# Attention in units of two heads, cross attention with a bank per head, and a layer norm beside other matrices

## The diff under test

The causal attention goes in eight units of two heads, with four sets of buffers and four pairs of PSUM banks, in rounds: in one round the engines do the scores of one unit, the transposes of the unit two before, and the values of the one three before. Scores are only computed for blocks up to the diagonal (128 keys for the first 128 queries, 256 for the others), and only the diagonal blocks are masked. Queries, keys and values are read where the projections left them, and the output goes from PSUM into the high and low parts directly. The first two units begin beside the value projection.

In cross attention each head has a PSUM bank of its own. The scores of the first three heads are issued between the slabs of the query projection, and the softmax goes head by head. The layer norm ahead of it is cut into steps that are issued beside the eight slabs of the memory's keys and values. The load of the memory and its rounding are moved ahead, beside the last matrix of the first mixer. A matrix that follows another one waits, by `behind_of`, for one result of that matrix and not for all. In many other places the helper `after` with one label is written out as the wait that it makes; these lines are left out.

```diff
             if r >= L.depth:
                 pe.wait_ge(*m.at(f"{L.name}.out{r - L.depth}"))
+            elif L.behind_of:
+                pe.wait_ge(*m.at(f"{L.behind_of}.out{r}"))
...
+def act_slot(k, L, j, ops):
+    for part in range(PARTS):
+        act_piece(k, PARTS * ahead(k, L.first + j) + part)
+        next(ops, None)
+    in_turn(ops)
...
+    def act(self, beside=None):
...
+            if beside and j == 1:
+                beside()
...
 class CrossAttention:
...
+        self.MK = Linear(k, f"{nm}.mk", M_MK[layer], feature(mem.Mx, T), T, ready=["mem.lo"], behind_of=source)
+        self.MV = Linear(k, f"{nm}.mv", M_MV[layer], feature(mem.Mx, T), T, kind="tokens", behind_of=f"{nm}.mk")
+        self.XQ = Linear(k, f"{nm}.xq", M_XQ[layer], feature(split, T), T, ready=norm.ready, behind_of=f"{nm}.mv")
+        self.slots = [(L, j) for L in (self.MK, self.MV) for j in range(4)]
...
-        pe_linear(k, self.MK)
-        pe_linear(k, self.MV)
-        pe_linear(k, self.XQ)
-        after(k, pe, f"{nm}.xq.out3")
...
+        for slot, (L, j) in enumerate(self.slots):
+            pe_slab(k, L, j)
+            if slot == 0:
+                for g in range(self.norm.done_behind, 4):
+                    self.norm.pe_mean(g)
+            if slot in (1, 2):
+                self.norm.pe_var(2 * slot - 2)
+                self.norm.pe_var(2 * slot - 1)
+        for j in range(4):
+            pe_slab(k, self.XQ, j)
+            if j:
+                self.pe_scores(j - 1)
+        m.name(f"{nm}.xq.multiplied", "piece_used")
+        self.pe_turn(0)
+        self.pe_scores(3)
+        self.pe_turn(1)
+        self.pe_values(0)
+        self.pe_values(1)
+        for h in (2, 3):
+            self.pe_turn(h)
+            self.pe_values(h)
+    def pe_scores(self, h):
+        k, m, pe, nm = self.k, self.k.m, self.k.pe, self.nm
+        after(k, pe, f"{nm}.xq.out{h}", f"{self.norm.name}.std")
+        for qt in range(2):
+            for t in (2 * h, 2 * h + 1):
+                ins = pe.matmul(k.bank(4 + h, qt * T, T), self.Q[:, t * T + qt * P:t * T + qt * P + P], self.mem.Kall[:, t * T:(t + 1) * T],
+                                start=t == 2 * h, stop=t == 2 * h + 1)
+        ins.then_inc(*m.up("att_pe", f"{nm}.s{h}"))
...
+        for slot, (L, j) in enumerate(self.slots):
+            ops = self.act_norm(slot)
+            for part in range(PARTS):
+                act_piece(k, PARTS * (L.first + j + 1) + part)
+                next(ops, None)
+            in_turn(ops)
+            act.wait_ge(m.sem("piece_used"), L.last_piece(j))
+            (take_k, take_v)[slot // 4](j, L.result(j))
...
+        for j in range(4):
+            act_slot(k, self.XQ, j, self.act_beside(j))
+            act.wait_ge(m.sem("piece_used"), self.XQ.last_piece(j))
+            take_q(j, self.XQ.result(j))
+        self.act_turn(0)
+        in_turn(self.act_exp(2))
+        self.act_turn(1)
+        self.act_high(0)
+        in_turn(self.act_exp(3))
+        self.act_high(1)
+        for h in (2, 3):
+            self.act_turn(h)
+            self.act_high(h)
...
+    def act_norm(self, slot):
+        norm = self.norm
+        if slot in (1, 2):
+            for u in (2 * slot - 2, 2 * slot - 1):
+                norm.act_square(u)
+                yield
+        if slot == 3:
+            norm.act_root()
+            yield
+        if slot >= 4:
+            for t in (2 * slot - 8, 2 * slot - 7):
+                norm.act_high(t)
+                yield
+                norm.act_out(t)
+                yield
...
+        for slot, (L, j) in enumerate(self.slots):
+            ops = self.dve_norm(slot)
+            for part in range(PARTS):
+                dve_piece(k, PARTS * (L.first + j + 1) + part)
+                next(ops, None)
+            in_turn(ops)
...
+        for j in range(4):
+            dve_slot(k, self.XQ, j, self.dve_beside(j))
+        self.dve_divide(1)
+        self.dve_max(2)
+        self.dve_divide(2)
+        self.dve_low(0)
+        self.dve_max(3)
+        self.dve_low(1)
+        self.dve_divide(3)
+        self.dve_low(2)
+        self.dve_low(3)
...
 class Moba:
...
-        self.Qs, self.Ks, self.Vs = k.new("q_heads", 2 * T), k.new("k_heads", 2 * T), k.new("v_heads", 4 * P)
-        self.S, self.PT, self.st = k.new("probs", 8 * T), k.new("probs_t", 8 * T), k.new("stats", 16)
+        self.S, self.PT = ([k.new(f"{n}{i}", 2 * self.W) for i in range(4)] for n in ("probs", "probs_t"))
...
+    def bank(self, i):
+        return (4, 6, 0, 2)[i % 4]
...
+        for j in range(4):
+            pe_slab(k, self.LV, j)
+            if j in (1, 2):
+                self.pe_scores(j - 1)
+        m.name("mo.v.multiplied", "piece_used")
+        self.rounds(self.pe_round)
+    def pe_round(self, r):
+        if 0 <= r - 3 < 8:
+            self.pe_values(r - 3)
+        if 0 <= r - 2 < 8:
+            self.pe_turn(r - 2)
+        if r < 8:
+            self.pe_scores(r)
+    def pe_scores(self, i):
+        k, m, pe = self.k, self.k.m, self.k.pe
+        after(k, pe, f"mo.q.out{i // 2}", f"mo.k.out{i // 2}")
+        if i > 3:
+            pe.wait_ge(*m.at(f"mo{i - 4}.lo"))
+        elif i > 1:
+            pe.wait_ge(*m.at("mo.v.out3"))
+        for qt in range(2):
+            for e in range(2):
+                p_ = slice(64 * e, 64 * e + 64)
+                ins = pe.matmul(k.bank(self.bank(i) + e, qt * P, P + qt * P), self.Q[p_, i * T + qt * P:i * T + qt * P + P],
+                                self.K[p_, i * T:i * T + P + qt * P], start=True, stop=True)
+        ins.then_inc(*m.up("att_pe", f"mo{i}.s"))
+    def pe_turn(self, i):
+        k, m, pe = self.k, self.k.m, self.k.pe
+        after(k, pe, f"mo{i}.pr0", f"mo{i}.pr1")
+        for e in range(2):
+            for b in range(3):
+                ins = pe.transpose(k.bank(self.bank(i) + e, b * P, P), self.S[i % 4][:, e * self.W + b * P:e * self.W + b * P + P], k.cc("ident"))
+        ins.then_inc(*m.up("att_pe", f"mo{i}.pt_p"))
+    def pe_values(self, i):
+        k, m, pe = self.k, self.k.m, self.k.pe
+        after(k, pe, f"mo{i}.pt", "mo.v.out3")
+        pt = self.PT[i % 4]
+        for kt in range(2):
+            for e in range(2):
+                p_, d = slice(64 * e, 64 * e + 64), kt * D + i * P + 64 * e
+                ins = pe.matmul(k.psum[p_, self.bank(i), kt * P:T], self.Vt[:, d:d + 64], pt[:, e * self.W + kt * T:e * self.W + T + kt * P],
+                                start=kt == 0, stop=kt == 1)
+        ins.then_inc(*m.up("att_pe", f"mo{i}.o_p"))
...
+    def act_round(self, r):
+        if 0 <= r - 2 < 8:
+            self.act_turn(r - 2)
+        if r < 8:
+            in_turn(self.act_exp(r))
+        if 0 <= r - 3 < 8:
+            self.act_high(r - 3)
+    def act_exp(self, i):
+        k, m, act = self.k, self.k.m, self.k.act
+        act.wait_ge(*m.at(f"mo{i}.mx"))
+        for qt in range(2):
+            for e in range(2):
+                o, w = qt * P, P + qt * P
+                ins = act.activation(self.S[i % 4][:, e * self.W + o:e * self.W + o + w], k.bank(self.bank(i) + e, o, w), ACT.Exp, scale=HD ** -0.5,
+                                     bias=self.maxima(i, qt)[:, e:e + 1], accum_out=self.sums(i, qt)[:, e:e + 1])
+            ins.then_inc(*m.up("att_act", f"mo{i}.e{qt}"))
+            yield
+    def act_turn(self, i):
+        k, m, act = self.k, self.k.m, self.k.act
+        act.wait_ge(*m.at(f"mo{i}.pt_p"))
+        act.activation(tiles(self.PT[i % 4][:, :], self.W), self.scores(i), ACT.Copy).then_inc(*m.up("att_act", f"mo{i}.pt"))
+    def act_high(self, i):
+        k, m, act = self.k, self.k.m, self.k.act
+        after(k, act, f"mo{i}.o_p", "mo.v.multiplied")
+        act.activation(at(self.split.hi, i, T), k.bank(self.bank(i), 0, T), ACT.Copy).then_inc(*m.up("att_act", f"mo{i}.hi"))
...
+        for j in range(4):
+            dve_slot(k, self.LV, j, self.dve_beside(j))
...
+    def dve_round(self, r):
+        if r < 8:
+            self.dve_max(r)
+        if 0 <= r - 1 < 8:
+            self.dve_divide(r - 1)
+        if 0 <= r - 3 < 8:
+            self.dve_low(r - 3)
+    def dve_max(self, i):
+        k, m, dve = self.k, self.k.m, self.k.dve
+        after(k, dve, f"mo{i}.s", "load.causal")
+        s = self.scores(i)
+        diagonal = s.rearrange("p e (b n) -> p e b n", n=P)[:, :, 0:3:2, :]
+        mask = self.am[:, 0:P].rearrange("p (e b n) -> p e b n", e=1, b=1).broadcast_to([P, 2, 2, P])
+        dve.tensor_tensor(diagonal, diagonal, mask, ALU.add).then_inc(*m.up("att_dve"))
+        dve.wait_ge(*m.prev("att_dve"))
+        for qt in range(2):
+            dve.tensor_reduce(self.maxima(i, qt), s[:, :, qt * P:P + 2 * qt * P], AX.X, ALU.max).then_inc(*m.up("att_dve"))
+        dve.wait_ge(*m.prev("att_dve"))
+        mx = self.st[:, 8 * i:8 * i + 4]
+        dve.tensor_scalar(mx, mx, -HD ** -0.5, None, ALU.mult).then_inc(*m.up("att_dve", f"mo{i}.mx"))
+    def dve_divide(self, i):
```

(95 more changed lines are left out.)

557 lines of the change are left out of this document (254 added, 303 removed).

## The computation

```python
# layer 1 mixer: q, k, v of 16 heads x 64
s_own = jnp.einsum("bhqd,bhtd->bhqt", qb, k_own).astype(F32) * scale
s_own = jnp.where(k_pos[None, :] <= q_pos[:, None], s_own, -jnp.inf)
p = jax.nn.softmax(jnp.concatenate([s_sel, s_own], axis=-1), axis=-1)
...
mix = _moba_attention(q.reshape(hs), k.reshape(hs), v.reshape(hs)) @ odd_w_out[j]
x = _layer_norm(DEEPNORM_ALPHA * x + mix, ln_mix_g[layer], ln_mix_b[layer])
# both layers: 4 heads x 256 on the memory
q = (x @ wq).reshape(bsz, s, XATTN_HEADS, XATTN_HEAD_DIM)
k, v = jnp.split(mem @ wkv, 2, axis=-1)
sc = jnp.einsum("bshd,bmhd->bhsm", q, k).astype(F32) * XATTN_HEAD_DIM ** -0.5
p = jax.nn.softmax(sc, axis=-1).astype(v.dtype)
o = jnp.einsum("bhsm,bmhd->bshd", p, v).reshape(bsz, s, D_MODEL)
xa = o @ wo
```

## The kernel as it stood

| What | Value |
|---|---|
| Median of three runs (lowest, highest) | 2765.54 us (2761.8, 2766.94) |
| Profiled execution: its time, its span | 2767.81 us, 2766.2 us |
| TensorE (PE) busy, share of the span | 2462.5 us, 89% |
| VectorE (DVE) busy | 1481.0 us, 54% |
| ScalarE (ACT) busy | 1167.5 us, 42% |
| Chain that ended last, by engine | PE 80%, DVE 13%, ACT 5%, DMA 1% |
| Of it on the line of the weight matmuls (L355) | 63% |
| Mean granted clock of TensorE | 0.947 of full speed |

### Profiler output for the unedited kernel

How to read it: one execution, slowest core, us unless ns; L and a number is a source line. 1 busy time by engine, 2 the same in 40 slices (tenths; PEclk the granted TensorE clock), 3 DMA queues, 4 the chain that set the end, 5 groups by cost and what they waited for, 6 DMA issues and landing times.

```text
span 2766.2 us, 39122 instructions
## 1 busy us (share of the span) xinstructions
PE 2462.5 (89%) x16588; PEld 2179.9 (79%) x16588; DVE 1481.0 (54%) x2464; ACT 1167.5 (42%) x2153; POOL 78.4 (3%) x56
## 2 busy tenths in 40 slices
PE   8978999878899886888997997899999899877999
PEld 8967888778799885878996754687787689867999
DVE  7775444554565544545655897533333522444665
ACT  5543222444455554544544344332232432433554
POOL 0012222000000000000000000000000000000000
PEclk9989999989999997999998998999999899988999
DMA  6313555334254440332543210122322222402444
GB/s 243 141 73 136 181 180 183 138 117 143 90 185 161 163 153 0 122 137 108 184 146 129 77 46 0 61 95 70 104 95 72 98 100 98 168 0 93 162 170 141
DMA packets 49310, 329.37 MB, mean 119 GB/s; under 512 B 5360, under 2 KB 6512, under 8 KB 15344
## 3 DMA queue, kind: packets, MB, share of 16 engines
q1 hardware_dynamic: 46944, 320.19, 32.5%
q10 hardware_dynamic: 2192, 6.69, 0.7%
HBM read 325.80 MB, written 1.05 MB: 118 GB/s over the span
## 4 chain that ended last, share of the span: by engine, by line
PE 80%; DVE 13%; ACT 5%; issue 1%; DMA 1%; SPq 0%; ACTq 0%; DVEq 0%
PE psum L355 63%; DVE conv L2044 3%; PE psum L1444 2%; PE psum L879 2%; PE psum L1107 2%; PE psum L1096 1%; PE psum L1104 1%; PE psum L2134 1%; DVE norm_tiles L1531 1%; DVE rstd L1523 1%; ACT piece_hi L321 1%; PE psum L1435 1%; DVE piece_lo L343 1%; DVE modulated_lo L1548 1%; ACT x L1510 1%
## 5 line engine op out<-in xcount | busy, mean ns | idle before, releaser
L343 DVE TENSOR_TENSOR piece_lo<-ring,piece_hi 128x512 fp32r<-128x512 f32 (+1 forms) x1100 | 715.2, 653 | 855.3 <-ACT piece_hi L321 842.1
L321 ACT ACTIVATE piece_hi<-ring 128x512 fp32r<-128x512 f32 (+1 forms) x1100 | 656.9, 600 | 981.7 <-PE psum L355 969.3
L355 PE MATMUL psum<-modulated_hi,piece_hi 128*128 128x512 f32 (+1 forms) x1152 | 403.4, 350 | 46.8 <-DVE modulated_lo L1548 32.2
L355 PE MATMUL psum<-x_hi,piece_hi 128*128 128x256 f32 x1392 | 400.0, 287 | 28.0 <-DVE x_lo L1548 12.2
L355 PE MATMUL psum<-modulated_lo,piece_hi 128*128 128x512 f32 (+1 forms) x1152 | 397.6, 345 | 0.0
L355 PE MATMUL psum<-modulated_hi,piece_lo 128*128 128x512 f32 (+1 forms) x1152 | 397.1, 345 | 0.0
L355 PE MATMUL psum<-x_hi,piece_lo 128*128 128x256 f32 x1392 | 394.1, 283 | 0.0
L355 PE MATMUL psum<-x_lo,piece_hi 128*128 128x256 f32 x1392 | 394.1, 283 | 0.0
L355 PEld LDWEIGHTS psum<-x_hi,piece_hi 128*128 128x128 f32 x1392 | 266.8, 192 | 35.9 <-issue 23.9
L355 PEld LDWEIGHTS psum<-modulated_hi,piece_hi 128*128 128x128 f32 x1152 | 220.1, 191 | 89.9 <-issue 44.0
L355 PEld LDWEIGHTS psum<-x_lo,piece_hi 128*128 128x128 f32 x1392 | 267.5, 192 | 0.6 <-issue 0.5
(11 more groups left out here) (388 smaller groups left out, 3858.5 us busy)
## 6 DMA issues: line engine op xcount, KB each, us to landing
ring<-in_w_ada SPq DMA_DIRECT2D x48, 1024.0 KB, 4.8
ring<-in_w SPq DMA_DIRECT2D x44, 1024.0 KB, 4.8
ring<-in_gu SPq DMA_DIRECT2D x44, 1024.0 KB, 4.8
ring<-in_w_ret SPq DMA_DIRECT2D x24, 1024.0 KB, 4.8
ring<-in_w_in SPq DMA_DIRECT2D x23, 1024.0 KB, 4.8
ring<-in_w SPq DMA_DIRECT2D x32, 704.0 KB, 4.0
ring<-in_down SPq DMA_DIRECT2D x32, 704.0 KB, 4.0
ring<-in_w_kv SPq DMA_DIRECT2D x16, 1024.0 KB, 4.8
```

What stands on the lines that cost most here:

```text
L321: act.activation(k.piece_hi[p % PIECES][:, 0:hi - lo], k.ring[s % RING][:, lo:hi], ACT.Copy).then_inc(*m.up("piece_hi"))
L343: dve.tensor_tensor(k.piece_lo[p % PIECES][:, 0:hi - lo], k.ring[s % RING][:, lo:hi], k.piece_hi[p % PIECES][:, 0:hi - lo].bitcast(F32), A ...
L355: ins = pe.matmul(out, l, r, start=start and q == 0, stop=stop and q == 2)
```

## Timing with the edit

Run time went down by 3.2%.

The changed kernel takes 2676.93 us (median of four runs, 2673.39 to 2679.53) against 2765.48 us before: a ratio of 0.9681, with a 95% interval of 0.9664 to 0.9698. That is 88.6 us less.

A forecast was written before the change was run, and what follows sets the result against it. It took engines waiting in turn, not TensorE, as the limit where the change acts. Savings of 32, 26, 4, 15 and seven or eight us sum to 84 to 85 off 2765.5: 2681 us, between 2655 and 2710.

The forecast's parts named there:

- The causal attention: Causal attention in rounds of units: about 43 us plus 2 us delay, so 77 us become 45, 32 saved.
- delay in the value projection: Beside the causal attention's start: the value projection was expected to lose 2 us, counted within the 45 us.
- The estimate of a round that has to wait: Causal attention from the fifth unit on: scores wait for an earlier unit's low part; 6.5 us, against 4 us without waiting.
- The norm beside the keys and values: Norm before cross attention, beside the memory's keys and values: of 19.56 us, 12 to 13 saved per layer, 26 in all.
- the prediction's way to a slower kernel: ScalarE and VectorE round weights too late; 28 slabs each last over 3 us longer, giving 2770 us; slower 0.02.
- The argument against it: Against late weight rounding on the slabs: two queues of work that each fill less than a slab's time.
- The memory: Layer 0's memory load, before cross attention: 4 us more saved there, beyond the norm's saving.
- The heads of cross attention: Cross attention, heads in turn: three of four scores move into the query projection; 28 us become about 20.5, 15 both layers.
- The waits between matrices: Between one matrix and the next: waits of about 1.2 us each, seven or eight us saved in all.

## Looking back

### Why the prediction was right, and where it was mis-sized

The prediction was 2681 us, 84 to 85 us less than before; measured were 88.6 us less. The direction and the size came out. That the sum is so close is in part luck: the norm was put too high, and the memory and the heads too low. The parts are these.

**The main cause.** The change gave TensorE work to do, or took work away, where it stood and waited. The largest single part is the causal attention: with the old class put back alone the kernel takes 2711.84 us, 34.9 us more than the changed kernel's 2676.93. The next is the layer norm ahead of cross attention: with it alone on the engines again the kernel takes 2696.58 us, 19.7 us more. The rest, some 34 us, is taken apart by the traces and not by runs. The kernel with the norm alone again has all other parts of the change, so its trace is compared with that of the kernel before. From the first query matmul to the first output matmul of cross attention it takes 41.13 us in layer 0 and 43.72 us in layer 1, where the kernel before takes 50.66 and 52.09 us, together 17.9 us less (in layer 1 at the same granted clock, 0.93, in layer 0 at 1.00 instead of 0.95). In the stretches of the norm and the memory's keys and values, which end at the first query matmul, it is 10.3 and 3.2 us shorter, in layer 0 mostly by the memory's load, rounding and low part (4.78, 1.92 and 2.29 us), which stood in the chain of waits before and don't now. The small remainder lies in other stretches; the 1,482 us at the end, whose code is the same, are 3.4 us shorter.

**The causal attention, forecast as 77 us that become 45.** 43.2 us were measured, with 3.4 us of delay in the value projection where 2 us were forecast. The estimate of a round that has to wait, 6.5 us from one masked sum and one exponential, was right: such rounds last 6.3 to 6.45 us, and most are closed by what the prediction named, the low part that VectorE writes last and ScalarE rounds behind the exponentials. The prediction did not say what follows from that: such rounds are worth hardly more than the old order. It said that the engines wait for one another because the old passes share one set of buffers, and this reason was not confirmed: with the same units in the old order, two at a time and nothing beside the projection, the kernel takes 2677.34 us, the same. So units in flight are not what the term is made of, and its size came out for another reason than the stated one. That kernel still has the four sets of buffers; what these alone are worth stays open. Half of what the attention gains is shown to be less work: with the blocks above the diagonal computed again, the kernel takes 17.1 us more. The other half was not run alone; that it is mostly the copies is argued from the old trace, which has them in the chain, in each later pass 0.59 us for the output, 0.63 us for the queries and 0.53 us for the values, and at the end 1.92 us and 2.30 us for the whole output's high and low part. That the rounds' order is what kept them from gaining was shown by another order of the same steps: 2669.84 us, 7.1 us less, with rounds of 4.36 us.

**The norm beside the keys and values, forecast as 12 to 13 us in each layer.** It is 10 us: 19.7 us for both layers, by the kernel with the norm alone. The stretch of the norm and the keys and values, up to the first query matmul, gained what was forecast: it takes 77.27 and 76.96 us, and 90.93 and 89.90 us with the norm alone. The term that was too small is the delay that the company costs, and it comes behind that stretch. In the second half of the eight slabs the chain of waits leaves TensorE and goes through ScalarE and VectorE, where the norm's steps stand between the pieces of the weights (the changed kernel, layer 0):

```profile
611.18 0.69 DVE piece_lo L344
611.87 0.40 DVE x_lo L1594
...
612.87 0.41 DVE norm_tiles L1568
...
617.96 0.69 DVE piece_lo L344
...
628.61 0.41 DVE x_lo L1594
...
629.06 10.77 PE psum L356 x78
```

A slab takes TensorE 5.6 us, and the chain there needs 6.8 us for one: the step that begins at 611.18 us begins again, one slab later, at 617.96. TensorE itself loses nothing on these slabs (it is busy for 77.06 of the 77.27 us). It loses afterwards: it does 18 query matmuls from 623.60 us on, and then stands for 2.6 us until the low part of the norm's last tile is there and it can go on at 629.06. Layer 1 has the same wait of 2.6 us. From the first query matmul to the first output matmul TensorE stands for 5.7 us in each layer, and for 2.8 us with the norm alone. In layer 0 its matmuls are slower there too, busy for 42.80 us at a granted clock of 0.90, against 38.31 us at 1.00. This is close to the prediction's way to a slower kernel, in which the two engines, in order with other work, round the weights too late; here it is above all the norm's last low part that comes late. The argument against it, that each queue's work fills less than a slab's time, does not hold for these four slabs, since the two engines wait for each other in turn. The delay cost some 3 us of standing in a layer, where over 3 us for each of 28 slabs would have been needed.

**The memory, forecast as 4 us in layer 0.** It was too small: 9.0 us of the chain went. Up to the first query matmul layer 0 took 8.1 us longer than layer 1, which has no such load, and takes 0.3 us longer now.

**The heads of cross attention, forecast as 15 us for both layers.** The traces show 17.9 us, with the norm alone; in the changed kernel itself the two stages are only 8.2 us shorter than before, since the norm's delay falls into them. The reason that the prediction gave, scores moved into the query projection, was not confirmed: with all scores behind the query projection the stage is 46.70 us in both layers, and 46.15 us with them beside it, at the same granted clock of 0.96 (layer 1). What is left as a reason are the finer steps, one head after the other; that is argued, since they were not undone by themselves. The kernel with the scores behind the projection as a whole took 2684.77 us, 7.8 us more; in its trace these two stages are together no longer than in the changed kernel's, and where the time lies in the other executions was not found.

**The waits between matrices, forecast as seven or eight us.** They lie inside the stretches above and were not measured apart, so this term stays unchecked.

**A gain that the prediction left out** is the clock. Without the gaps of the norm, the granted clock up to the first query matmul is 0.98 where it was 0.88 in layer 0, and 0.97 where it was 0.92 in layer 1. For the same matmuls TensorE is busy there for 77.06 us instead of 82.61 us, and for 76.75 us instead of 80.31 us. This is a part of what these stretches gained, and not to be added to it.

### What to carry to other kernels

Before counting on units in flight, follow one round from an instruction to the same instruction of the next round, through each engine's program order: where the loop passes through every engine, as here, look at the order inside the round before adding buffers. Work that is left out is a surer gain than work that is overlapped, when three engines take turns: here the blocks above the diagonal alone were 17 us. Where a stage leaves TensorE idle and the next matrix doesn't depend on it, put the stage's steps between that matrix's pieces, and count what the two helping engines then need for one slab when they wait for each other; what they fall behind is paid where the next matrix needs the stage's result.

### What the runs showed of the hardware

Smaller tiles pay a fixed share for each instruction. Groups by line and shape in the changed kernel, from 985 to 1040 us (busy, mean ns, idle before):

```profile
L1991 ACT ACTIVATE probs<-psum,stats 128x256 f32<-128x256 f32 x16 | 7.4, 475 | 0.0
...
L1991 ACT ACTIVATION_READ_ACCUMULATOR probs<-psum,stats 128x1 f32 x31 | 6.3, 203 | 0.0
...
L2054 DVE TENSOR_TENSOR probs<-probs,stats 128x512 f32<-128x512 f32 x8 | 5.5, 685 | 0.0
...
L1991 ACT ACTIVATE probs<-psum,stats 128x128 f32<-128x128 f32 x15 | 5.4, 363 | 17.7 <-DVE stats L2043 17.7
...
L2054 DVE TENSOR_TENSOR probs<-probs,stats 128x256 f32<-128x256 f32 x8 | 3.4, 425 | 0.3
```

Half the columns take an exponential from 475 to 363 ns, and each exponential that sums its row is followed by a read of the sum of 203 ns; these reads are 6.3 us of ScalarE's time in that window, nearly as much as the exponentials of 256 columns. On VectorE 256 columns take 425 ns, 512 take 685 ns, and the 1,024 of the kernel before took 1225 ns. The Trainium skill, in "VectorE: DVE Perf Modes", section "The TRN2 errata", gives an fp32 `tensor_tensor` addition as the number of columns plus 151, divided by 0.96, in ns, and calls it exact at 512 and 2,048 columns. An estimate by it is 424, 691 and 1224 ns, and the rows here, which are multiplications, agree within 1%.

The engines' independence helped less than the number of buffers suggests. The Trainium skill, in "Trainium Architecture — The Big Picture", section "What this means for kernel authors", says that the engines run in parallel, and that a matmul does not block a copy on VectorE unless one puts a semaphore between them. The trace fits that: the round closed through the kernel's own semaphore waits and the order of each engine's program, and with the same work and the same waits another order alone took it from 6.3 to 4.36 us.
